# Moving the first two gate-weight quarters from the first tile's gathers to the second tile's

## The edit

The load of the two quarters comes after the wait for the end of the first tile's expert picking (`now_used`) and after the load of `ple_rows`. ScalarE copies the two quarters shortly before the second tile. GpSimd subtracts the first before its group pair 17 and the second after it. TensorE multiplies with them one group pair later than before.

```diff
             stream(wq, 0, BLOCKS_WQ, WQ0)
+            sp.wait_ge(now_used, UNITS + 1)
+            sp.dma_start(ple_rows, g_ple.to_broadcast([P, D])).then_inc(gain_in[2], 16)
             for j in range(2):
                 load(j, PLE0 * RING + j, w_gate, j, 0)
-            sp.wait_ge(now_used, UNITS + 1)
-            sp.dma_start(ple_rows, g_ple.to_broadcast([P, D])).then_inc(gain_in[2], 16)
...
             gather_v(0, 0)
-            for j in range(2):
-                make_lo(PLE0 * RING + j, j)
-            with pool.Fori(1, TT * GROUPS // 2) as i:
-                for par in range(2):
-                    gather_u(par, i * 2 + par)
-                    gather_v(1 - par, i * 2 + (par - 1))
+            def groups(first, last):
+                with pool.Fori(first, last) as i:
+                    for par in range(2):
+                        gather_u(par, i * 2 + par)
+                        gather_v(1 - par, i * 2 + (par - 1))
+
+            groups(1, GROUPS // 2 + 1)
+            make_lo(PLE0 * RING, 0)
+            groups(GROUPS // 2 + 1, GROUPS // 2 + 2)
+            make_lo(PLE0 * RING + 1, 1)
+            groups(GROUPS // 2 + 2, TT * GROUPS // 2)
...
-                    add_rows(1, GROUPS // 2 + 1, GROUPS // 2 + 2)
+                    add_rows(1, GROUPS // 2 + 1, GROUPS // 2 + 3)
                     pe.wait_ge(xT_v, 2 * 8 + 4)
                     for j in range(SPLIT):
                         wait_half(0, PLE0, j)
                         token_half(0, 0, j, j // HALVES)
-                    add_rows(1, GROUPS // 2 + 2, GROUPS)
+                    add_rows(1, GROUPS // 2 + 3, GROUPS)
...
-                hi_quarters(at_m + (1 if m else 0), at_m + RING)
+                hi_quarters(at_m + (1 if m else 0), at_m + RING - (2 if m == BLOCKS_WQ - 1 else 0))
...
-            groups(1 + UNITS // 2, GROUPS // 2 + 1)
+            groups(1 + UNITS // 2, GROUPS // 2)
+            hi_quarters(PLE0 * RING, PLE0 * RING + 2)
+            groups(GROUPS // 2, GROUPS // 2 + 1)
```

## The program it belongs to

```python
# PEER: 8 heads x 16 experts a token, out of 16384 experts
u = u_tab[it]                                    # 128 rows of 2048 for each token
a = einsum('thkd,td->thk', u, xt)
w = gelu(a) * gt
h = h + einsum('thk,thkd->td', w, v_tab[it])     # 128 more rows
# the last projection
g = sigmoid(rmsnorm(h, norm_ple_g) @ ple_w_gate) # 2048 x 2048 weights
h = h + g * (p @ ple_w_proj)
```

## The kernel as it stood

| what | value |
|---|---|
| median of 3 runs | 2016.65 us (2014.92 to 2017.1) |
| span of the profiled execution | 2014.4 us, on record beside these runs as a separate execution |
| PE, DVE, ACT, POOL busy | 1682.4, 1010.1, 337.2, 1157.7 us |
| gathers (queue q0) | 536.90 MB, 64.7% of the span on all 16 DMA engines |
| weights and other loads (queue q1) | 120.94 MB, 17.8% of the span |
| the chain that ended last | DMA 14% (all of it rows of `u_tab`), PE 11%, issue 5%, POOL 4% |

### Profiler output for the unedited kernel

The page is one execution under the profiler, slowest core; times in us unless marked ns, Lnnn a source line. Parts: engine busy times, 40 slices in busy tenths (PEclk is TensorE's granted clock), DMA queues, the critical chain, the costliest instruction groups (busy, mean ns, idle before and its releaser), DMA issues. The chain is left out here.

```text
span 2014.4 us, 19058 instructions
## 1 busy us (share of the span) xinstructions
PE 1682.4 (84%) x6271; PEld 1030.1 (51%) x6271; DVE 1010.1 (50%) x1767; ACT 337.2 (17%) x474; POOL 1157.7 (57%) x735
## 2 busy tenths in 40 slices
PE   7999999898975777777878787887888887878798
PEld 6988899787962332333333333343333333333376
DVE  3011410702688888875555555655464645455312
ACT  4334533343430000000000000100000000000144
POOL 4878688685775444445454545455555554555175
PEclk9999999998998888889888888999888898989899
DMA  7545455463568999999999999999999999999752
GB/s 268 179 156 188 131 192 178 148 213 133 173 243 358 396 390 382 372 394 423 422 422 422 422 422 422 422 421 421 422 422 422 422 422 422 422 422 422 282 208 84
DMA packets 133580, 658.92 MB, mean 327 GB/s; under 512 B 12300, under 2 KB 12580, under 8 KB 66980
## 3 DMA queue, kind: packets, MB, share of 16 engines
q0 software_dynamic: 73728, 536.90, 64.7%
q1 hardware_dynamic: 59668, 120.94, 17.8%
q10 hardware_dynamic: 144, 0.52, 0.1%
HBM read 656.23 MB, written 2.10 MB: 327 GB/s over the span
## 5 line engine op out<-in xcount | busy, mean ns | idle before, releaser
L671 PE MATMUL ps<-big,tmp 128*128 128x512 f32 x2048 | 1014.5, 659 | 278.3 <-DVE tmp L1272 278.3
L671 PEld LDWEIGHTS ps<-big,tmp 128*128 128x128 f32 x2048 | 428.7, 213 | 862.9 <-issue 533.9
L1257 DVE CUSTOM_DVE_ANT_0 big<-big,xn 128x2048 f32<-128x2048 f32 x256 | 597.8, 2346 | 451.1 <-DMA big<-in_peer_u,idx_u 444.5
L396 POOL DMA_INDIRECT big<-in_peer_v,idx_v x256 | 412.3, 1610 | 467.9 <-PE ps L671 439.9
L386 POOL DMA_INDIRECT big<-in_peer_u,idx_u x256 | 241.5, 944 | 177.8 <-DVE dots L1257 62.4
L378 POOL TENSOR_TENSOR w_lo<-big,w_hi 128x1024 fp32r<-128x1024 f32 x104 | 253.2, 2441 | 128.3 <-ACT w_hi L761 128.2
L378 POOL TENSOR_TENSOR w_lo<-raw,w_hi 128x1024 fp32r<-128x1024 f32 x104 | 249.0, 2403 | 65.2 <-ACT w_hi L761 65.1
L462 PE MATMUL ps<-xT_hi,w_lo 128*128 128x256 f32 x896 | 256.5, 286 | 5.8 <-DVE xT_lo L976 2.7
L466 PE MATMUL ps<-xT_hi,w_hi 128*128 128x256 f32 x896 | 255.4, 285 | 0.0
L464 PE MATMUL ps<-xT_lo,w_hi 128*128 128x256 f32 x896 | 255.3, 285 | 0.0
L887 ACT ACTIVATE act_now<-dots 128x4 f32<-128x4 f32 x64 | 13.1, 205 | 1083.7 <-DVE dots L1257 1083.7
(11 more groups left out here) (190 smaller groups left out, 721.1 us busy)
## 6 DMA issues: line engine op xcount, KB each, us to landing
raw<-in_w_in SPq DMA_DIRECT2D x28, 1024.0 KB, 5.1
big<-in_w_in SPq DMA_DIRECT2D x28, 1024.0 KB, 5.1
raw<-in_w_out SPq DMA_DIRECT2D x8, 1024.0 KB, 5.0
big<-in_w_out SPq DMA_DIRECT2D x8, 1024.0 KB, 5.0
raw<-in_peer_wq SPq DMA_DIRECT2D x8, 1024.0 KB, 5.1
big<-in_peer_wq SPq DMA_DIRECT2D x8, 1024.0 KB, 5.1
raw<-in_ple_w_gate SPq DMA_DIRECT2D x8, 1024.0 KB, 6.3
big<-in_ple_w_gate SPq DMA_DIRECT2D x8, 1024.0 KB, 5.0
```

The source lines that it names most:

```text
L396: pool.indirect_dma_start(out=v_rows[s], out_offset=None, in_=v_tab[:, :], in_offset=bass.IndirectOffsetOnAxis(ap=idx_v[par][:, s:s + 1], ...
L671: last_mm = nc.tensor.matmul(ps[4 * t + n][:, :], v_diag[s], v_rows[s][:, n * NB:(n + 1) * NB], start=False, stop=True, skip_group_check=True)
L1257: v.tensor_tensor_reduce(out=u_rows[s], in0=u_rows[s], in1=xn[:, t, :], scale=1.0, scalar=0.0, op0=ALU.mult, op1=ALU.add, accum_out=dots[p ...
```

## Expected

The prediction took the DMA engines, full at 422 GB/s, to bound the kernel from about 900 us to the end of the gathers. Its terms, -6, +5 to 6 and +1.6, gave about +1 us: 2017.5 us, range 2012.5 to 2021.5.

## Timing with the edit

The edit hardly moved the run time (+0.18%).

The changed kernel takes 2019.42 us (median of 20 runs, 2015.06 to 2023.24), the kernel before 2015.48 us (20 runs beside them, 2013.9 to 2019.2). The ratio is 1.0018, 95% interval 1.0012 to 1.0025: the kernel is slower by about 2 to 5 us, 3.6 by the ratio.

The account below looks back on a forecast made before the run.

Parts of the forecast that it names:

- The gain in the first tile: Near 602 us, first tile: without GpSimd's four subtractions, the DMA engines' idle share, 0.31 of 20 us, is won back: 6 us.
- The 9.7 us that the dot product lost: First tile: next u gathers wait 9.7 us too long for a dot product; four queued v gathers cover part.
- The load: About 880 us, after the first tile's picking: two quarters, 2.1 MB, at 422 GB/s in full DMA engines cost 5 to 6 us.
- The subtractions in the second tile: Between second-tile gathers: each pair, 4.6 us, delays u gathers by about 4 us; 0.8 us lost per quarter, 1.6 together.
- the 3.8 of cover: At the u gathers near 1272 us: rows needed 9.3 us after issue could come after about 5.5, covering 3.8 of 4.6.
- The sum: Whole kernel: -6 for the first tile, +5 to 6 for the load, +1.6 for the subtractions, or about +1 us.
- The forecast of no change beyond 0.2%: Whole kernel: time stays within 0.2% of the kernel before, chance 0.58; slower had 0.24.
- The way to a faster kernel that the prediction named: Load near 880 us and second-tile subtractions fall wholly into slack, keeping the 6 us: about 2011 us; chance of faster 0.18.

## Afterwards

### Why the prediction got the direction right and one term wrong

The main cause of the measured slowdown (2019.42 us for 2015.48, 3.6 us by the ratio of the runs) is that GpSimd's subtractions, once moved to the second tile, hold up VectorE's dot products in a stage that the DMA engines bound, and cost 5 to 6 us there. The change wins about 6 us in the first tile and spends about 4 of them on the moved load, so this cost decides. The terms as timed add up: -5.6 for the first tile, +4.0 for the load and +5.2 to 5.4 for the subtractions are +3.6 to 3.8, each term known to about 2 us.

**The gain in the first tile** was forecast as 6 us, from the idle share of the DMA engines around the long dot product (0.31 of 20 us). It held. With the first tile's subtractions cut from 512 to 8 columns, the kernel before took 2009.28 us, 5.6 us less by its ratio; in the traces the change gains 6.8 us in the first tile. The 9.7 us that the dot product lost were not the gain, since queued v gathers covered a part of them, as the prediction said.

**The load** was forecast at 5 to 6 us, 2.1 MB at 422 GB/s. With the load alone put back the kernel took 2014.75 us, a ratio of 0.9998 for 1.0018: 4.0 us, give or take about 2. The traces show 5.5 us lost around the load and 1.7 without it, so 3.8. The mechanism was right; the size reads a little high, but lies within the uncertainty.

**The subtractions in the second tile** are the term that failed. The prediction let each pair hold up the u gathers by "about 4 us", reckoned with 4.6, took 3.8 of those as covered by the queue, and so came to 0.8 for each and 1.6 together. The trace of the changed kernel gives 6.0 together: its lead, the time by which a group's dot products are done earlier than in the kernel before, falls by 3.1 us around the first pair and 3.0 around the second. At the first pair the dot products come 5.2 us late, and 2.1 of that is made good one group later: so the queue covered 2.1 and not 3.8. The DMA engines lost about as much: in the two stretches of 20 us around the pairs they moved 352 and 363 GB/s, where it had been 423 and 422, and that is worth 3.4 and 2.8 us. Two things made the cost larger. A dot product beside a pair takes 7.44 us and not 2.29, 5.15 more, since it comes to its end only after both subtractions; the prediction's own rows showed this, 9.7 us longer beside 9.22 of subtractions. And once the queue is empty, refilling it costs again: behind the second pair the first u row came 5.6 us after its issue, the second 3.8 us later where 2.5 is the pace. As an estimate, 5.15 less the 3.8 of cover is 1.4, and 1.3 for the slow second row makes 2.7, near the 3.0. The slow second row can be seen only behind the second pair; behind the first, VectorE is busy with the first tile's sum.

With the subtractions moved to where VectorE waits for rows anyway, the kernel took 2013.28 us, and with them cut to 8 columns 2013.88 us. That is 5.2 and 5.4 us less than the whole change by the ratios, and in both the DMA engines stayed full at the start of the second tile (share 1.01). So neither the 4.65 us of GpSimd as such nor the later products of TensorE cost the time. Both runs also take most of GpSimd's time from in front of the u gathers, so that these waited for the dot product and not for GpSimd is read from the trace of the changed kernel alone: behind the first pair they are issued 0.8 us after the long dot product ends and 3.0 us after the subtractions do, and behind the second the profile names the dot products as what released them.

The Trainium skill, SBUF — State Buffer, section "Who interferes with whom", says that a VectorE instruction with two inputs in SBUF contends with a GpSimd instruction that reads SBUF, and that whoever issues first holds the shared port pair for the whole instruction while the other blocks. The trace agrees that one blocks the other: the pair of subtractions takes 4.64 us beside a dot product and 4.65 without one, and the dot product takes 7.44 for 2.29. It differs on the order: the dot product is recorded 0.65 us ahead of the first subtraction (1264.72 and 1265.37), and yet ends 2.15 us after the second.

The sum was +1 us, and with 6.0 for 1.6 and 4 for 5 to 6 it would have been about +4. That the time came within 2 us of the forecast 2017.5 us is in part luck: the load was put 1 to 2 us too high against subtractions over 4 us too low, and the kernel before came out 1.2 us below the three runs that the forecast started from. The forecast of no change beyond 0.2% held narrowly (1.0018, and the interval reaches 1.0025). The way to a faster kernel that the prediction named, load and subtractions wholly in slack, is out: they cost 4.0 and over 5 us where the change put them.

### What to carry to other kernels

When work moves from a stage with room to a stage that a full queue bounds, cost it twice: its bytes at the rate of the full queue, and every wait that it causes against the cover that the queue has, with the cost of refilling once the cover is used up. Where two engines exclude each other, place the work by what the other one does at that moment: the same 4.65 us cost about 3 us beside a dot product that the next u gathers waited for, and nothing that the trace shows behind those gathers. The load at its old place together with the subtractions behind the u gathers was not run; from the terms above, an estimate is some 5 us less than the kernel before. Counting the lead group by group through two traces splits a small difference into its pieces when the total time can't.

### What the hardware did that was not expected

A dot product that started 0.65 us before a row of subtractions ended about 2.15 us after the whole row, whether it had two (4.64 us, 7.44 in all) or four (9.22 us, 12.02 in all). It isn't always so: near 577 us in the kernel before, two subtractions took 7.47 us together, and the two dot products beside them 4.43 and 4.45 us, so there both engines were slowed. What decides between the two is not shown. The first two gate-weight quarters, issued at 876 us into the full queue, landed 20.3 and 31.5 us later, where the loads of `wq` in the same kernel took about 5; yet their place cost the kernel only about 4 us.
